# The mixing's output product in three split passes, with low parts written by GpSimd

## What was changed

The four units of `EO0` and `EO1` are split like the others: they take slots in ScalarE's ring of high parts. Their low parts are written by GpSimd, with a semaphore of its own. The activations' high part is written by ScalarE and their low part by VectorE. The splits of the query weights come later in both engines' programs, and the convolution half is turned one tile earlier (at the second tile of the product instead of the third).

```diff
-WHOLE = ("ga", "gg", "q", "g", "EO0", "EO1")
+WHOLE = ("ga", "gg", "q", "g")
+POOL_SPLIT = [u for u in SPLIT_UNITS if SOURCES[u][0] in ("EO0", "EO1")]
...
 # TensorE
-                if k == 2:
+                if k == 1:
                     mix_turn(1, "conv_mix_ready", conv_mix)
-            direct("EO0", 0, both, first_mix, units=(0,), fold=False)
-            direct("EO0", 0, both, halves("mix_ready"), units=(1,), fold=False)
+            gemm("EO0", 0, own, first_mix, units=(0,))
+            gemm("EO0", 0, own, halves("mix_ready"), units=(1,))
...
-            direct("EO1", 0, both, units=(0,), fold=False)
+            gemm("EO1", 0, own, units=(0,))
             norm_turn(1, 0)
-            direct("EO1", 0, both, units=(1,), fold=False)
+            gemm("EO1", 0, own, units=(1,))
...
 # ScalarE
             hi_through("V00")
-            for i in range(1, 4):
+            for i in range(1, 3):
                 mem_key(1, i)
+            hi_through("EO0", 0)
+            mem_key(1, 3)
             act.wait_ge(s("o_ps"), 1)
...
+            hi_through("EO0", 1)
             act.wait_ge(s("conv_centred"), 1)
             nc.scalar.activation(scratch[:, 3], conv_mix, ACT.Square, accum_out=ln_ss).then_inc(s("ln_squared"), 1)
-            hi_through("XQ00", 0)
 
             def mixed(half):
                 act.wait_ge(s("mix_ps"), half + 1)
-                copy(a_full[:, 4 * half:4 * half + 4], by_head(aux_ps[half][:, :])).then_inc(s("mix_ready"), 1)
+                copy(a_hi[:, 4 * half:4 * half + 4], by_tile(aux_ps[half][:, :], P)).then_inc(s("mix_hi"), 1)
...
-            hi_through("XQ01", 0)
+            hi_through("EO1", 0)
+            mixed(1)
+            hi_through("EO1", 1)
             mem_value(0, 0)
             mem_value(0, 1)
-            mixed(1)
+            hi_through("XQ00", 0)
+            hi_through("XQ01", 0)
...
-            hi_through("XQ00", 1)
             norm_hi(1, 0)
+            hi_through("XQ00", 1)
...
 # VectorE
             ts(ln_ms, ln_ss, 1.0 / B_CH, EPS, ALU.mult, ALU.add).then_inc(s("ln_ms"), 1)
-            lo_through("XQ00", 0)
             dve.wait_ge(s("ln_root"), 1)
             step(stt(conv_mix, conv_mix, ln_rstd, late_rows[:, 1], ALU.mult, ALU.mult))
             settle()
             tt(conv_mix, conv_mix, late_rows[:, 2], ALU.add).then_inc(s("conv_normed"), 1)
 
+            def mix_lo(half):
+                dve.wait_ge(s("mix_hi"), half + 1)
+                k = slice(4 * half, 4 * half + 4)
+                tt(a_lo[:, k], by_tile(aux_ps[half][:, :], P), a_hi[:, k].bitcast(F32),
+                   ALU.subtract).then_inc(s("mix_ready"), 1)
+
+            mix_lo(0)
             dve.wait_ge(s("conv_tanh"), 1)
             stt(conv_mix, scratch[:, 3], 1.0, conv_mix, ALU.add, ALU.mult).then_inc(s("conv_mix_ready"), 1)
-            lo_through("XQ01", 0)
+            mix_lo(1)
...
             residual("EO", 0)
+            lo_through("XQ00", 0)
             norm_lo(1, 0)
+            lo_through("XQ01", 0)
+            residual("EO", 1)
             lo_through("XQ00", 1)
-            residual("EO", 1)
+            norm_lo(1, 1)
             lo_through("XQ01", 1)
-            norm_lo(1, 1)
...
 # GpSimd
+            def split_low(name, n):
+                u = CHUNKS[name].units[n]
+                kt, pair = UNITS[u][0], SPLIT_NUMBER[u] % RING
+                pool.wait_ge(w_hi_ready, SPLIT_NUMBER[u] + 1)
+                tt(low(u)[:, 0:kt], home(u)[:, 0:kt], w_hi[:, pair, 0:kt].bitcast(F32),
+                   ALU.subtract).then_inc(s("w_lo_by_pool"), 1)
+
+            split_low("EO0", 0)
             pool.wait_ge(s("o_ms"), 1)
             inverse_root(o_rstd, o_ms, HEADS, "o_root")
             pool.wait_ge(s("ln_ms"), 1)
             inverse_root(ln_rstd, ln_ms, 1, "ln_root")
+            split_low("EO0", 1)
+            split_low("EO1", 0)
+            split_low("EO1", 1)
```

More of the change, by code:

```diff
@@ L232 @@
 ATTENDED_ENDS = CHUNKS["K1_00"].units[0], CHUNKS["QKVq1"].units[0]
-WHOLE = ("ga", "gg", "q", "g", "EO0", "EO1")
+WHOLE = ("ga", "gg", "q", "g")
 SPLIT_UNITS = [u for u in range(FIRST_DIRECT) if SOURCES[u][0] not in WHOLE]
 SPLIT_NUMBER = {u: n for n, u in enumerate(SPLIT_UNITS)}
+POOL_SPLIT = [u for u in SPLIT_UNITS if SOURCES[u][0] in ("EO0", "EO1")]
+VECTOR_SPLIT = {u: n for n, u in enumerate(u for u in SPLIT_UNITS if u not in POOL_SPLIT)}
 LANDINGS = 12
@@ L443, in wait_split @@
         def wait_split(eng, u):
-            eng.wait_ge(w_lo_ready, SPLIT_NUMBER[u] + 1)
+            if u in POOL_SPLIT:
+                eng.wait_ge(s("w_lo_by_pool"), POOL_SPLIT.index(u) + 1)
+            else:
+                eng.wait_ge(w_lo_ready, VECTOR_SPLIT[u] + 1)
         def used_free(eng, u):
@@ L469, in split_lo @@
             for u in units:
-                if u not in SPLIT_NUMBER:
+                if u not in VECTOR_SPLIT:
                     continue
@@ L1634, in ffn_1 @@
                 store(act, 1)
+            norm_hi(1, 0)
             hi_through("XQ00", 1)
-            norm_hi(1, 0)
             hi_through("XQ01", 1)
```

## The program it belongs to

```python
# layer 0
h = rmsnorm(x, norm_mix[0])
q, fz, iv, g, ga, gg = jnp.split(h @ even_w_in[0], EVEN_SPLITS, axis=-1)
o_a = hgrn2_mixer(q, fz, iv, g, lb, out_norm)     # 512 channels, RMSNorm per head, gated
o_b = conformer_conv(ga, gg, conv_w, conv_b, ln_g, ln_b)   # 512 channels, LayerNorm, SiLU
x = x + jnp.concatenate([o_a, o_b], axis=-1) @ even_w_out[0]   # 1024x1024: the product changed
q = rmsnorm(x, norm_xattn[0]) @ xattn_w_q[0]      # its weights' splits are moved
...
```

## The kernel as it stood

| what | value |
| --- | --- |
| median of 3 runs | 455.52 us |
| the profiled execution: its time | 454.28 us |
| the profiled execution: span of its slowest core | 452.7 us |
| TensorE (PE) busy | 441.5 us, 98% of the span |
| VectorE (DVE) busy | 253.9 us, 56% |
| ScalarE (ACT) busy | 219.4 us, 48% |
| GpSimd (POOL) busy | 29.8 us, 7%, 28 instructions |
| DMA | 136.75 MB, mean 302 GB/s |
| chain that ended last, by engine | PE 93%, DVE 2%, DMA 2%, ACT 1% |

### One profiled run, no edit

One profiled execution on the slowest core, in us unless ns is written; L12 is line 12 of the kernel. 1 busy time (PEld: TensorE's weight loads), 2 busy tenths in 40 slices (PEclk: granted clock), 3 DMA queues, 4 the chain that ended last, 5 costly groups with the idle time before them and its releaser, 6 DMA issues.

```text
span 452.7 us, 7857 instructions; the slowest of 8 cores (450.5 to 452.7 us)
## 1 busy us (share of the span) xinstructions
PE 441.5 (98%) x2727; PEld 334.2 (74%) x2727; DVE 253.9 (56%) x393; ACT 219.4 (48%) x328; POOL 29.8 (7%) x28
## 2 busy tenths in 40 slices
PE   8999999999999999999999999999899999999994
PEld 8789987779996588887888888846563676666662
DVE  1954799898977366779999979423310101000001
ACT  4965777642427366678877758243303321211100
POOL 0010004214200000002000000020100000000000
PEclk9999999999999999999999999999989999999998
DMA  7999995597749999899999999999999989999990
GB/s 191 294 341 339 333 344 200 130 327 265 240 145 308 332 341 354 271 324 337 338 344 318 308 326 345 337 347 347 342 342 328 337 271 320 332 347 347 345 320 24
DMA packets 21686, 136.75 MB, mean 302 GB/s; under 512 B 2440, under 2 KB 3336, under 8 KB 6160
## 3 DMA queue, kind: packets, MB, share of 16 engines
q1 hardware_dynamic: 21488, 136.12, 90.6%
q10 hardware_dynamic: 160, 0.13, 0.1%
HBM read 135.97 MB, written 0.26 MB: 301 GB/s over the span
## 4 chain that ended last, share of the span: by engine, by line
PE 93%; DVE 2%; DMA 2%; ACT 1%; issue 1%; SPq 0%; POOLq 0%; DVEq 0%; ACTq 0%
PE gemm_ps L668 21%; PE gemm_ps L649 13%; PE gemm_ps L651 12%; PE gemm_ps L650 12%; PE gemm_ps L672 6%; PE gemm_ps L684 5%; PE aux_ps L604 5%; PE gemm_ps L644 2%; DMA w_raw<-in_stream 2%; PE gemm_ps L645 2%; PE gemm_ps L646 2%; PE aux_ps L1081 2%; PE aux_ps L1053 2%; PE gemm_ps L699 2%; PE aux_ps L858 1%
## 5 line engine op out<-in xcount | busy, mean ns | idle before, releaser
L475 DVE TENSOR_TENSOR low_raw<-w_raw,w_hi 128x2048 fp32r<-128x2048 f32 (+2 forms) x38 | 78.1, 2062 | 9.9 <-ACT w_hi L466 9.9
L466 ACT ACTIVATE w_hi<-w_raw 128x2048 fp32r<-128x2048 f32 (+2 forms) x38 | 65.5, 1735 | 5.6 <-PE gemm_ps L651 4.4
L649 PE MATMUL gemm_ps<-w_hi,a_hi 128*128 128x512 f32 x120 | 48.8, 407 | 0.2 <-DVE a_lo L1907 0.2
L651 PE MATMUL gemm_ps<-w_hi,a_lo 128*128 128x512 f32 x120 | 47.0, 392 | 0.0
L475 DVE TENSOR_TENSOR low_extra<-w_extra,w_hi 128x2048 fp32r<-128x2048 f32 x19 | 43.3, 2286 | 6.3 <-ACT w_hi L466 6.3
L668 PE MATMUL gemm_ps<-w_raw,a_full 128*64 128x256 f32 x368 | 44.2, 392 | 1.1 <-DVE a_full L2051 1.0
L668 PEld LDWEIGHTS gemm_ps<-w_raw,a_full 128*64 128x64 f32 x368 | 26.7, 141 | 15.1 <-issue 3.7
L466 ACT ACTIVATE w_hi<-w_extra 128x2048 fp32r<-128x2048 f32 x19 | 36.2, 1918 | 2.9 <-PE gemm_ps L651 2.8
L2154 POOL TENSOR_TENSOR stat<-stat,minus_half 128x1 f32<-128x1 f32 (+2 forms) x11 | 13.1, 1194 | 371.1 <-DVE stat L1931 156.5
L1787 DVE SCALAR_TENSOR_TENSOR conv_y<-arena,vec,conv_y 128x128 f32<-128x128 f32 x120 | 33.1, 349 | 0.1
L650 PE MATMUL gemm_ps<-low_raw,a_hi 128*128 128x512 f32 x72 | 28.1, 390 | 0.0
(11 more groups left out here) (267 smaller groups left out, 823.1 us busy)
## 6 DMA issues: line engine op xcount, KB each, us to landing
w_raw<-in_stream SPq DMA_DIRECT2D x72, 1024.0 KB, 14.6
w_extra<-in_stream SPq DMA_DIRECT2D x36, 1024.0 KB, 11.8
w_high<-in_stream SPq DMA_DIRECT2D x12, 1024.0 KB, 21.0
w_raw<-in_stream SPq DMA_DIRECT2D x5, 512.0 KB, 9.2
xt_raw<-in_x_feat SPq DMA_DIRECT2D x3, 512.0 KB, 10.7
mem_tok<-in_mem SPq DMA_DIRECT2D x1, 1024.0 KB, 28.0
w_extra<-in_stream SPq DMA_DIRECT2D x2, 512.0 KB, 26.6
xt_raw<-in_x_feat SPq DMA_DIRECT2D x2, 256.0 KB, 5.8
```

Of the source, the lines that this page charges most:

```text
L466: nc.scalar.activation(w_hi[:, pair, 0:kt], home(u)[:, 0:kt], ACT.Copy).then_inc(w_hi_ready, 1)
L475: nc.vector.tensor_tensor(low(u)[:, 0:kt], home(u)[:, 0:kt], w_hi[:, pair, 0:kt].bitcast(F32), ALU.subtract).then_inc(w_lo_ready, 1)
L649: nc.tensor.matmul(o, hi(k), w_hi[:, slot, n], start=first, stop=False)
L651: mm = nc.tensor.matmul(o, lo(k), w_hi[:, slot, n], start=False, stop=last)
```

## Expected

The prediction took TensorE, busy for 98% of the span, as the bound. Delays of 3, 3 and 2.5 us (8.5) less 2.7 us gained were given as about +5.5 us: 461 us, 8 times in 10 between 454.5 and 466 us.

## Timing with the edit

Change in run time: +5.1%.

The changed kernel takes 478.01 us (median of 4 runs, 476.85 to 478.25) against 455.32 us before (median of 4: three at 454.95 to 455.52, one at 474.92): a ratio of 1.0511, with a 95% interval of 1.0497 to 1.0525. It is slower by 22.7 us, above the predicted range of 454.5 to 466 us. Nearly every kernel here has single executions in which some cores run at a lower clock than the others and the time is longer; the ratios and their intervals leave these out.

A forecast was written before the change was run, and what follows sets the result against it.

The forecast's parts named there:

- Sixteen tiles in three split passes instead of full fp32 give 2.7 us: Mixing units on TensorE: a tile falls from 0.86 us to 0.69 us, which removes 2.7 us from the path.
- GpSimd needs an estimated 4.8 us for a low part: GpSimd's four subtractions of 128x2048: 4.8 us each, estimated between 5.9 us and 3.8 us scaled from smaller ones.
- VectorE's instructions with two SBUF inputs stand still: VectorE beside GpSimd's subtractions: it stands still until GpSimd is done, expected three times; earlier 2.40 us instead of 0.75 us.
- GpSimd's first low part: Starting near 128.6 us, it holds up VectorE's last taps and low part some 4.5 us; with 1.5 us slack, costs 3 us.
- GpSimd's second: Starting behind the layer norm's root, it holds the norm and first mixed low part about 3 us beyond TensorE's 141.9 us.
- The third and fourth: TensorE waits for the second half's low parts, and the query weights' low part is blocked: 2.5 us more.
- The sum, 8.5 - 2.7: Whole kernel: 8.5 us of delays less the 2.7 us gain, given as about +5.5 us, for 461 us.
- nothing later absorbs the loss: Rest of the kernel: the about +5.5 us stays in the time, since TensorE stays full to the end.

## Looking back

### Why the prediction was wrong

Main cause: of the 22.7 us by which the change made the kernel slower, some 19.6 us are TensorE's clock. TensorE had to wait 3.85 us for the activations' first low part, which VectorE writes behind the layer norm's multiply, and GpSimd's subtraction held that multiply up; behind that wait it ran at half clock for some 3.5 us, and from some 155 to 317 us all eight cores of the profiled execution had a granted clock of 0.81, over the products in split passes, which took 157.2 us instead of 137.7 us. With 18 matmuls of a matrix of ones put into that wait, and all else as changed, the kernel took 458.44 us instead of 478.01 us, at a clock of 1.00. The changed kernel shows the same price by itself: in one of its four executions cores 0 to 3 kept a clock of 0.99 and took 454.5 to 456.9 us, beside 473.9 to 475.2 us on cores 4 to 7 at 0.93.

How often a core had the lower clock (below 0.96 in the mean) tells more of what brings it. Counted over cores and executions: in the changed kernel in 28 of 32 cases, in the kernel before with a 4.66 us pause put in in 28 of 48; in the kernel before beside it in none of 104, with all low parts written by VectorE in 2 of 32, with one of the four in 8 of 80, and with the wait filled by matmuls of ones in none of 32. The wait makes it likely; it is neither certain with it nor excluded without it.

- Sixteen tiles in three split passes instead of full fp32 give 2.7 us. Borne out, as far as the runs can tell: with all four low parts written by VectorE, and the first residual waiting for half of x only, the kernel took 452.03 us against 454.86 us.
- GpSimd needs an estimated 4.8 us for a low part. Right: 4.57 to 4.62 us where it ran alone.
- While GpSimd reads SBUF, VectorE's instructions with two SBUF inputs stand still. Right: the layer norm's multiply took 4.98 us instead of 0.75 us. It is also the instruction that made the wait: with the second low part given to VectorE it took 0.75 us, and the kernel 455.05 us.
- GpSimd's first low part would hold up VectorE's last taps and its own low part, and cost 3 us. Wrong in its way: VectorE was ahead, its low part took 2.28 us as ever, and GpSimd waited instead (7.06 us). But GpSimd's late end held a small VectorE operation of the layer norm, 1.64 us instead of 0.17 us. TensorE came to its next transposes about 0.3 us later, and the norm's root, behind which the second subtraction and the multiply start, came at 139.13 us instead of 137.49 us.
- GpSimd's second would cost about 3 us beyond the time at which TensorE wants the mixed low part. Right in its kind, and near in size with luck: TensorE stood idle for 3.85 us, but by an estimate from the rows some 1.3 us of it are the root's lateness of 1.6 us (less TensorE's own 0.3 us), which belongs to the first low part.
- The third and fourth would cost 2.5 us. Hidden in the changed kernel: TensorE, slowed by its clock, came late enough for them, and VectorE's low part of the query weights, though held to 4.76 us instead of 2.28 us, made no wait. With the clock kept at 1.00 by the matmuls of ones, TensorE waited 1.5 us for them.
- The sum, 8.5 - 2.7, given as +5.5 us (the terms make 5.8), for 461 us. Here the prediction failed: it counted a wait of TensorE at its own length and had no term for what the clock does behind one. The waits less the gain came to about +3.5 us (458.44 against 454.92 us); the missing term was the 19.6 us. The prediction had said that nothing later absorbs the loss; nothing did, and it grew instead.

The kernel before held a hint: its clock row has an 8 in slice 30, and the table by stretch gives, on core 5, a granted clock of 0.73 from 325 to 330 us, behind small matmuls with waits of up to 1.04 us between them (columns as in the tables above: stretch, length, busy PE, PEld, DVE, ACT, POOL, granted clock, DMA share, GB/s).

```profile
325.00:330.00 5.00, 3.96 (x30) 2.18 (x30) 0.42 (x1) 1.03 (x2) 0.00 (x0) 0.73 1.00 352
```

There the direct products follow, and no 0.81 came; but it shows that waits of TensorE in this kernel can have a price beyond their length.

The Trainium skill, page TensorE: Matmul & The Clock Gate, Part 1, states both levels: the clock falls to 1.2 GHz when TensorE has been idle, and a current limit takes a die to 13/16 of full speed when three or more of its cores run dense matmuls. The trace agrees with both levels, 0.43 us a pass for the first and 0.81 for the second, and roughly with the second's holding while the load lasts: on core 0 it ended at 316.9 us, 1.3 us ahead of the last split pass's end. It does not agree with the rule as a certainty: the kernel before runs the same dense products on eight cores at 1.00, and so did the kernel with every added pass but no wait. Nor does it always take a whole die: in four of the six executions of the kernel before with the pause, one pair of a die's cores had the lower clock and the other not, as 0.924 on cores 0 and 1 beside 0.989 and 0.990 on cores 2 and 3. In this kernel it took the pause to bring it on in most executions.

What stays open is which part of pause and restart does it. In the profiled executions with a wait of this length, the idle TensorE, the half clock and the step back up to full came together; the matmuls of ones took away all three. These three are not enough by themselves: core 4 of the kernel before with the pause had all of them and stayed at 1.00. The same page says that operands of all ones never trip that limit; no run here shows it, and it means that those matmuls may have been a light load as well as a busy one. The kernel before with a 4.66 us pause put in (483.08 us) had 0.81 on cores 0 to 3 and 1.00 on cores 4 to 7 in the profiled execution, so chance, or something outside a core's program, has a part in it.

### What to carry to other kernels

Where TensorE is full and at full clock, a wait of some microseconds isn't priced at its own length: ask what clock comes behind it, and for how long dense work follows. Look for it first in the clock column, since the busy shares hide it (98% before and 97% after). Work given to GpSimd because it is idle (7% busy) can stop VectorE for a whole instruction: put such a 4.6 us instruction where VectorE has nothing short and critical to do, not straight behind the semaphore that both wait for, or leave it to VectorE, which needs 2.28 us for it. And where a wait of TensorE can't be avoided, matmuls into a bank that is overwritten next can keep it at work: here they saved 19.6 us, shown with operands of ones only.

### What the runs showed of the hardware that was not expected

- A wait of 3.85 us in one product was followed by 0.81 of the clock for 162 us, beginning 8.3 us after TensorE's restart (core 0); in the same dense stretch, with one low part given to VectorE, waits of 0.89 and 1.12 us were followed by neither the half clock nor 0.81 in the profiled execution.
- With the 4.66 us pause put into the kernel before, cores parted by pairs under the same program: 480.5 us (median of cores 0 to 3) and 459.6 us (cores 4 to 7) in one execution, and in another 0.924 on cores 0 and 1 only, 0.989 to 0.993 on the six others.
- The half clock need not begin with the restart: behind the 3.85 us wait, cores 2 to 6 first ran passes at full clock and fell to half about 1 us later.
- VectorE and GpSimd block each other in both orders: 7.06 instead of 4.57 us for GpSimd, 4.98 instead of 0.75 us for VectorE. Even a tensor_scalar on 128x4 elements, started while GpSimd's 7.06 us instruction was still running, took 1.64 us instead of 0.17 us and ended with it.
